# A hybrid attention and RWKV layer on 8 cores: one attention tile fewer projected ahead, and another order inside an attention slot

## The diff under test

`NEARLY` has six tiles in place of seven: tile 11 is projected inside the slots. Five tiles are started there, one every five slots from slot 0, where four tiles were started every six slots from slot 2. Their query parts come one slot after the keys' projection and the turned queries one slot later. Inside a slot the order on all engines becomes transposes (`tr`), values (`pv`), reciprocal (`nr`), scores (`sc`), projections, turned keys and queries. There are still 39 slots; mix has 347 rounds.

```diff
-NEARLY = ATILES[0:7]
+NEARLY = ATILES[0:6]
...
-    start = {t: 2 + 6 * n for n, t in enumerate(ATILES[len(NEARLY):])}
+    start = {t: 5 * n for n, t in enumerate(ATILES[len(NEARLY):])}
     place = {}
     for x in AUNITS:
-        place[x] = max(len(place), start.get(x[0], -7) + 7)
+        place[x] = max(len(place), start.get(x[0], -8) + 8)
     end = max(place.values()) + 4
     for i in range(end):
-        for x, p in place.items():
-            if i == p:
-                put(i, ("sc", x))
-        for x, p in place.items():
-            if i == p + 1:
-                put(i, ("nr", x))
-        for t, s0 in start.items():
-            if i == s0:
-                put(i, ("kv", t))
-            if s0 <= i < s0 + 4:
-                put(i, ("q", t, i - s0))
         for x, p in place.items():
             if i == p + 2:
                 put(i, ("tr", x))
         for x, p in place.items():
             if i == p + 3:
                 put(i, ("pv", x))
+        for x, p in place.items():
+            if i == p + 1:
+                put(i, ("nr", x))
+        for x, p in place.items():
+            if i == p:
+                put(i, ("sc", x))
+        for t, s0 in start.items():
+            if i == s0:
+                put(i, ("kv", t))
+            if s0 < i <= s0 + 4:
+                put(i, ("q", t, i - s0 - 1))
         for t, s0 in start.items():
             if i == s0 + 2:
                 put(i, ("kt", t))
-            if i == s0 + 4:
+            if i == s0 + 5:
                 put(i, ("qt", t, 0))
-            if i == s0 + 6:
+            if i == s0 + 7:
                 put(i, ("qt", t, 1))
```

## The program it belongs to

```python
h = layer_norm(x)
p = h @ w_in                                   # queries, keys, values; RWKV columns
q = rope(q, pos); k = rope(k, pos)             # 16 query heads, 2 key/value heads, 64 wide
# mixer A: chunks of 64 frames, each sees its own chunk and the two before it
s = einsum('bnqkgd,bnskd->bnkgqs', qc, kb) * ATT_SCALE
m = maximum(max(s, -1), sink); p = exp(s - m)
p = p / (sum(p, -1) + exp(sink - m))
att = einsum('bnkgqs,bnskd->bnqkgd', p, vb)
# mixer B: RWKV-7 recurrence over the sequence -> rw_out
h = layer_norm(ALPHA * h + concat(att, rw_out) @ w_out)
h = layer_norm(ALPHA * h + (gelu(gate) * val) @ w_down)   # gate, val = dwconv3(h @ w_up)
```

## Baseline

| What | us |
|---|---|
| Time, median of 3 executions | 2584.96 (2555.23 to 2762.41) |
| The profiled execution: its own time | 2551.14 |
| Its span in the profile (slowest core, core 0) | 2549.6 |
| Spans of the eight cores | 2530.2 to 2549.6 |
| PE busy, whole span | 2129.4 (84%) |
| DVE / ACT / POOL busy, whole span | 1370.5 / 1085.5 / 585.5 |
| First and last score maximum of the attention slots, start | 1226.3 / 1387.6 |
| Chain of waits: first long matmul piece behind the slots, start | 1399.02 |
| PE busy in 1200 to 1240 (granted clock 0.77) | 27.34 |
| PE busy in 1240 to 1280 (granted clock 0.83) | 34.12 |
| PE busy in 1280 to 1320 (granted clock 0.80) | 31.84 |
| PE busy in 1320 to 1360 (granted clock 0.76) | 33.35 |

### Profiler output for the unedited kernel

The page is one execution under the profiler, slowest core; times in us unless marked ns, Lnnn a source line. Parts: engine busy times, 40 slices in busy tenths (PEclk is TensorE's granted clock), DMA queues, the critical chain, the costliest instruction groups (busy, mean ns, idle before and its releaser), DMA issues.

```text
span 2549.6 us, 59609 instructions; the slowest of 8 cores (2530.2 to 2549.6 us)
## 1 busy us (share of the span) xinstructions
PE 2129.4 (84%) x23004; PEld 1274.4 (50%) x23196; DVE 1370.5 (54%) x2958; ACT 1085.5 (43%) x2119; POOL 585.5 (23%) x696
## 2 busy tenths in 40 slices
PE   1767777678787788888788986999999999999994
PEld 0334444445444344444344444666666666666662
DVE  2556566545565455644455348666631166665457
ACT  2666576555654455532356126333310033333124
POOL 0333234323332333322243330100001000001000
PEclk9888799878898888989785998999999999999997
DMA  5332344333432224240001432644334544444644
GB/s 126 84 76 44 73 88 93 68 84 68 84 60 43 51 52 78 42 113 1 12 11 26 67 56 48 108 73 71 65 63 75 95 75 72 73 73 66 105 84 144
DMA packets 62134, 177.90 MB, mean 70 GB/s; under 512 B 11968, under 2 KB 20832, under 8 KB 58880
## 3 DMA queue, kind: packets, MB, share of 16 engines
q0 software_dynamic: 41088, 139.15, 32.8%
q1 hardware_dynamic: 20768, 34.93, 4.1%
HBM read 300.40 MB, written 12.79 MB: 123 GB/s over the span
## 4 chain that ended last, share of the span: by engine, by line
PE 67%; DVE 12%; ACT 10%; issue 8%; DMA 2%; POOL 1%; DVEq 0%; ACTq 0%; SPq 0%; POOLq 0%
PE pIP L752 22%; PE pVB L752 10%; PE pPS L752 8%; PE pVA L752 6%; PE pVC L752 5%; PE pR L752 5%; PE pVA L753 3%; PE pVB L753 3%; PE pVC L753 2%; DVE WT L1765 2%; PE pR L753 1%; ACT WT L1313 1%; DMA S_s<-swkv_in 1%; ACT P L1420 1%; ACT VT L1318 1%
## 5 line engine op out<-in xcount | busy, mean ns | idle before, releaser
L752 PE MATMUL pIP<-hT,wsl 128*128 128x512 bf16 (+2 forms) x1675 | 371.3, 362 | 42.6 <-issue 18.6
L752 PEld LDWEIGHTS pIP<-hT,wsl 128*128 128x128 bf16 x1840 | 147.3, 103 | 208.0 <-issue 111.1
L752 PE MATMUL pIP<-h1T,wsl 128*128 128x354 bf16 (+1 forms) x1056 | 167.6, 317 | 20.6 <-ACT h1T L1486 20.6
L2139 POOL DMA_DIRECT2D wsl<-w_up x88 | 46.5, 531 | 550.1 <-PE pIP L752 188.9
L1765 DVE TENSOR_TENSOR WT<-pVB,WT 128x512 bf16<-128x512 f32 (+1 forms) x131 | 89.2, 681 | 148.8 <-PE pVB L753 135.6
L752 PE MATMUL pVB<-h1T,wsl 128*128 128x354 bf16 (+1 forms) x1056 | 165.7, 314 | 2.9 <-DVE acc L2034 2.9
L752 PEld LDWEIGHTS pIP<-h1T,wsl 128*128 128x128 bf16 x1056 | 103.2, 98 | 80.2 <-issue 21.5
L753 PE MATMUL pVA<-Lk,WT 64*64 64x64 bf16 (+1 forms) x2624 | 75.7, 199 | 80.9 <-ACT WT L1313 78.3
L752 PEld LDWEIGHTS pVB<-h1T,wsl 128*128 128x128 bf16 x1056 | 102.6, 97 | 60.8 <-issue 3.2
L753 PEld LDWEIGHTS pVA<-Lk,WT 64*64 64x64 bf16 (+1 forms) x2624 | 58.9, 112 | 141.8 <-issue 141.7
L2125 POOL DMA_DIRECT2D wsl<-w_rw x98 | 57.4, 588 | 269.4 <-PE pIP L752 186.7
(11 more groups left out here) (535 smaller groups left out, 4913.5 us busy)
## 6 DMA issues: line engine op xcount, KB each, us to landing
wsl<-w_rw POOLq DMA_DIRECT2D x98, 512.0 KB, 5.5
wsl<-w_up POOLq DMA_DIRECT2D x88, 512.0 KB, 6.2
wsl<-w_dn POOLq DMA_DIRECT2D x64, 352.0 KB, 5.8
xt<-xseq SPq DMA_DIRECT2D x16, 1024.0 KB, 5.2
wsl<-w_out POOLq DMA_DIRECT2D x16, 512.0 KB, 6.1
wab<-w_att POOLq DMA_DIRECT2D x5, 1024.0 KB, 13.1
h1T<-w_dn POOLq DMA_DIRECT2D x12, 352.0 KB, 17.9
y_main<-RB SPq DMA_DIRECT2D x8, 352.0 KB, 2.3
```

The source lines that it names most:

```text
L752: return pe.matmul(out, lhsT, rhs, start=start, stop=stop)
L2139: pool.dma_start(out=wsl[slot][:], in_=w_up[x[1]]).then_inc(*s.inc("w_slot%d" % slot, ("ld",) + x, by=16))
```

## Timing with the edit

Change in run time: +0.29%.

| | us |
|---|---|
| Time before, median of 21 executions beside those of after | 2554.49 (2546.4 to 2770.98) |
| Time after, median of 21 executions | 2565.2 (2553.18 to 2785.5) |
| Ratio after to before, 95% interval | 1.0029, 1.0017 to 1.0041 |
| Spans of the eight cores, profiled execution after | 2537.7 to 2563.7 |

The kernel became slower, by 0.29%, some 7 us. The ratio leaves out executions in which one half of the chip ran at a lower clock, so it isn't that of the medians.

The account below looks back on a forecast made before the run. In about 175 us of 2550, TensorE is busy some four fifths at a reduced clock, the rest waiting in a loop through DVE, ACT and POOL. -12 + 6 + 6 - 4 = -4 us; predicted 2552 us, range 2530 to 2590.

Parts of the forecast that it names:

- The rounds taken out of mix: End of mix: tile 11's rounds are removed, so the attention slots can begin 12 us earlier; -12 us.
- Tile 11's projection inside the slots: 26 slots, most already carrying a projection: 10 us of TensorE work in, 4 us of idle time out; +6 us.
- the better filled slots with projections ... give back perhaps 4: Slots with projections: transposes no longer wait behind a projection, which gives back perhaps 4 us.
- TensorE never waits for the loop while it has a projection to do: Slots with projections: TensorE does not wait for the loop through DVE, ACT and POOL; the projection partly fills idle time.
- The strongest way to the other side: Slots with projections: DVE's rotation waits for the projection ahead of the reciprocal; 1 us more in each of 26, about 2575 us.
- The tail: Last ten slots, without projections: the new order takes 4.1 us a slot against 3.5, 0.6 more each; +6 us.
- the loop that was named: Tail: scores come behind the transposes of the unit two slots earlier; 8.3 us per two slots, 4.1 a slot.

## Looking back

### Why the prediction was wrong

**The main cause of the measured outcome.** Two large effects of opposite sign nearly cancel. With the new tiles and the old order the kernel took 0.9873 of the time before (-32 us); with the old tiles and the new order 1.0123 (+31 us); together 1.0029 (+7 us). Measured from one operation in mix to the last score maximum, the median core gives this sum: 14.9 us saved ahead of the slots, 13.5 saved by query projections one slot behind the keys' (slots 161.3 to 147.8 us with that alone), 3.4 saved by the rest of the new tile schedule (147.8 to 144.4), and 36.1 lost by the order (144.4 to 180.5): +4.3 us. The order's cost outweighs all that the tiles bring, and it is what made the kernel slower.

**The rounds taken out of mix: held.** Forecast -12 us, measured -14.9.

**Tile 11's projection inside the slots, forecast +6 us: wrong.** In the old order five tiles in slots took 144.4 us, where four with the same delay of the queries took 147.8, and 144.3 on three of the cores. The fifth tile cost nothing: over the first 25 steps on one of those three cores TensorE's busy time rose from 88.5 to 96.9 us and its idle time fell from 17.9 to 9.6. (By the schedule 25 slots now carry a projection, not the 26 of the forecast; before it was 16.)

**What the prediction left out: the delay of the queries.** It treated the schedule as one tile more. In the kernel before, keys and first queries of a tile follow each other in one PSUM bank in one slot, and the queries waited 1.1 to 1.3 us each for VectorE's rotation and ScalarE's copy. The Trainium skill, "Perfetto Trace Analysis", section Optimization Strategy, reads the same gap repeating on an engine as a sign that there may be too little SBUF or PSUM for the next tile; the trace agrees, with the four waits of 4.7 us in all on the one bank. The delay alone, on one core, took those waits away (4.7 to 0.3 us, most of the 5.6 us less idle time) and made TensorE 13.2 us less busy for nearly the same work, with the granted clock of the first 25 steps at 0.92 in place of 0.79. The pause isn't what lowered the clock: sixteen key matmuls ahead of it took up to 3.59 us (1.91 at the higher level), behind a wait of 2.3 us in a slot without projections; of the four query parts behind the pause two took 3.4 to 3.6 us, the 1.2 GHz level, and two 1.89, the 2.4 GHz level; and with only the order changed all four took 1.89 behind the same pauses. The delay also spreads a tile's projections over five slots of six, where it was four, so that 20 slots carry one in place of 16. Whether that or the missing pause raised the clock was not tried. The Trainium skill, "TensorE: Matmul & The Clock Gate", section What's actually happening, says that the throttled state is the default and activity releases it; the trace agrees, as eight query matmuls took 3.39 us in the stretch behind the 2.3 us wait and 1.90 in the busy stretch after it.

**The failed step: "the better filled slots with projections ... give back perhaps 4".** The order took there 28.8 us (36.1 less the 7.3 that the last nine steps lost, 32.6 to 39.9). The assumption was that TensorE never waits for the loop while it has a projection to do. It waited 17.0 us for something that the prediction hadn't looked at: turned queries are put at the end of a slot into the two PSUM banks that hold everything TensorE turns, and in the new order the transposes of the next slot ask for these banks first, while ScalarE's and VectorE's copies stand behind exponentials, maximum and rotation. With only the turned keys and queries moved ahead of scores, reciprocal and projections, the slots fell from 180.5 to 167.7 us; outside the last nine steps that is 14.3 of the 28.8. With scores and reciprocal first in the slot again, and the projections still last, the slots fell to 152.7; the last 8.3 us are the place of the projections. Idle time isn't all of it: over the first 25 steps on one core the kernel after took 26.9 us more than the same tiles in the old order, 14.1 of them idle time and 12.8 longer busy time, at a granted clock of 0.87 in place of 0.95. The strongest way to the other side, as the prediction had it (1 us more in each slot with projections), pointed the right way, but it was too small, and it named the rotation ahead of the reciprocal, where the waits show the rotation ahead of the copies.

**The tail: size right, partly by luck.** Forecast +6 us for the steps without projections, measured +6.6 (33.3 to 39.9). The prediction set the pace by scores that come behind transposes, 4.1 us a slot; the pace was 4.4. It had overlooked a loop as long: scaling on GpSimd, transposes, VectorE's copy, reciprocal, scaling again, because VectorE now took the reciprocal behind the copy. With the scores alone moved to the front of the slot the nine steps still took 38.1 us; with scores and reciprocal in front, 32.6. So the loop that was named is not needed for most of the loss, and one that was not named is nearly enough; whether the named one alone would hold the tail was not tried. That a lower clock slowed the tail is ruled out: it is 0.50 in both orders.

**What stays open.** The two parts don't add up exactly: -31.8 and +31.0 us to the last maximum make -0.8, measured +4.3; so the order costs 5.1 us more with the new tiles, and why was not looked into. How much of the longer busy time would go with the waits, and which of their lengths or which work between them moves the clock, was not separated. Nor was it tried whether a second bank for the projections would bring as much as the delay of the queries.

### What to carry to other kernels

When several engines walk one list of steps in order, each pair of neighbours in that list is a possible wait: write down, for the new order, every loop that leads from one step through other engines back to the next, and also who has to empty a buffer before it is asked for again; a producer moved to the front of a step wants the copies of the last step done, so put those copies ahead of long work on their engines. Read a change with two parts as two changes, and try each alone: here one was worth -1.3% and the other +1.2%, and together they hid each other. Look for a repeated long step (10.4 us among steps of 3 to 6): here one user of a shared bank moved a step later, which also spread the work more evenly, brought 0.6%.

### What the runs showed of the hardware

TensorE's clock fell to its lower level behind pauses of 2 us, but not behind each of them. In the kernel after there are eight waits of 1.9 to 2.3 us for the turned queries on one core; behind six of them the next eight matmuls of 512 columns took 3.2 to 3.6 us, behind two 1.90. Behind pauses of 1.1 to 1.4 us at the shared bank it was 3.4 to 3.6 us twice and 1.89 six times, in two kernels; in all eight the keys ahead of the pause had run at the lower level, wholly or in part (3.0 to 3.6 us against 1.91). In the kernel with the new tiles and the old order the clock also fell behind waits of 1.1 and 1.3 us (3.56 and 3.14 us for the next eight matmuls). So the length of one pause doesn't tell the level behind it. Over the first 25 steps of the slots the granted clock moved between 0.74 and 0.95 by the order and the spread of the work alone, and TensorE's busy time for nearly the same groups of matmuls between 110.0 us (608 groups) and 88.5 us (595 groups). A sum that counts idle time alone misses what a change does to the clock: with the queries later that was 13.2 of 18.8 us on one core and 9.9 of 15.5 on another.
